# Gathering the up rows and the down rows of the picked experts separately, up rows two picks ahead

## The chip, the cores and the metric

One Trainium2 chip, one of its cores. The metric is the device time of one execution in microseconds (us), from the kernel's start to its end on that core. Lower is better. Engines are named as the profile names them: PE (TensorE), DVE (VectorE), ACT (ScalarE), POOL (GpSimd), SP (SyncE). A core has 16 DMA engines that all queues share.

## What is computed

A two-layer backbone over 256 latent and 256 context tokens of width 1024, all in float32. Each layer is a token mixer (pooling in layer 0, gated DeltaNet in layer 1) followed by PEER, a retrieval of experts. The change touches PEER only:

```
s1, i1 = top_k(scores of key half 1, 16);  s2, i2 = top_k(scores of key half 2, 16)
sc, pos = top_k(all 256 sums s1 + s2, 16)            # per token and head, 8 heads
eidx = the 8 * 16 = 128 experts of a token, gate = softmax(sc) per head
act  = gelu(einsum('td,ted->te', x, u_tab[eidx]), exact)   # one dot product of 1024 per pick
y    = einsum('te,ted->td', gate * act, v_tab[eidx])       # weighted sum of down rows
```

`u_tab` holds the up rows and `v_tab` the down rows, 16384 experts of 1024 floats each. PEER runs three times: for the latents of layer 0, for the context of layer 0, for the latents of layer 1 (the context of layer 1 needs none).

## The kernel before

PEER is written once per engine as `sparse_peer(g, ...)`, and g = 0, 1, 2 are its three runs. Tokens lie on the 128 partitions, so 256 tokens are two tiles (`NT` = 2). A **pick** i of a run is one column of the expert table for one tile: 128 tokens, each with its own expert. A run has `NPICK` = 2 x 8 x 16 = 256 picks; 16 in a row, with one head and one tile, form a **unit**. Over all runs a pick has the number n = 256 g + i.

What happens to a pick:

- POOL, `gather_rows` (L1513 to L1522): an indirect DMA fetches, for each partition, the row of its expert from `experts0` or `experts1`. A row of these tables is the up row with the down row behind it, 2048 floats or 8 KB, so a gather moves 128 x 8 KB = 1.05 MB into slot n mod 6 of `rows_uv` (`ROW_RING` = 6 slots, each with an up half `[:, 0]` and a down half `[:, 1]`). Before it POOL waits for `row_used` >= n - 5, that is until PE is done with the pick that had the slot before, and at the first pick of a unit for `picked` too.
- DVE, `dot(i)` (L1101 to L1107): waits for `row_in` of the slot, multiplies the up half with the tokens, which lie in PSUM (`h_tok`, the program's names are pG and pS), and sums along the row. The product is written over the up half. It counts up `dotted`.
- ACT (L589 to L598): gelu of the dot (L592), the gates on a diagonal (L576), and that times gelu (L598) into one of 4 slots of `diags`.
- PE (L1736 to L1742): waits for `diag_ready`, multiplies the diagonal with the two halves of 512 columns of the down row (L1740, each recorded as two), accumulates in PSUM `pY`, and counts up `row_used`.

The order on each engine is written out by hand. Between the dots DVE carries the routing of the next unit (L1025 to L1093, in the first nine picks of a unit) and in runs 0 and 1 parts of the adaLN projection (`mod_dot`, L1115 and L1118), whose tiles of 0.5 MB SP fetches at L491. In the first 40 picks of a run PE computes ten of the sixteen query blocks (L1666 to L1668), whose weights SP fetches too (L482).

Nothing but the ring of six slots and the units' `picked` sets when a gather is issued. The two tables are put together on the host, in `kernel`, L2105 and L2106.

Of the kernel before, what the change touches and what calls it, by code (L numbers as in the profile page):

```python
# [30 lines left out]
U32 = mybir.dt.uint32  # L31
# [14 lines left out]
HEADS = 8  # L46
TOPK = 16
NKEYS = 128
NT = T // P
# [30 lines left out]
NPICK = NT * HEADS * TOPK  # L80
ROW_RING = 6
DIAG_RING = 4
QUEUED = 6


def build(nc, a, out):
    ctx = ExitStack()
    with ctx:
# [3 lines left out]
        def sem(name):  # L92
            return ctx.enter_context(nc.semaphore(name))
# [241 lines left out]
        picked = sem("picked")  # L335
        row_in = [sem(f"row_in{i}") for i in range(ROW_RING)]
        dotted = sem("dotted")
# [524 lines left out]
        def _(ve):  # L862
# [189 lines left out]
            def sparse_peer(g, k0, after=None):  # L1052
# [47 lines left out]
                def dot(i):  # L1100

                    n = n0 + i
                    x = rows_uv[n % ROW_RING][:, 0]
                    if i % (NPICK // NT) == 0:
                        ve.wait_ge(h_tokens, NT * g + NT * i // NPICK + 1)
                    ve.wait_ge(row_in[n % ROW_RING], 16 * (n // ROW_RING + 1))
                    v.scalar_tensor_tensor(x, h_tok[NT * i // NPICK], 1.0, x, ALU.mult, ALU.mult, accum_out=dots[:, i:i + 1]).then_inc(dotted, 1)  # L1107
# [390 lines left out]
        def _(pool):  # L1498
            g_ = nc.gpsimd
# [12 lines left out]

            def gather_rows(g, table):  # L1513

                for i in range(NPICK):
                    n = NPICK * g + i
                    if i % TOPK == 0:
                        pool.wait_ge(picked, NT * HEADS * g + i // TOPK + 1)
                    if n >= ROW_RING:
                        pool.wait_ge(row_used, n - ROW_RING + 1)  # L1520
                    g_.indirect_dma_start(rows_uv[n % ROW_RING].rearrange("p a d -> p (a d)"), None, table,  # L1521
                                          bass.IndirectOffsetOnAxis(expert[:, i:i + 1].bitcast(U32), 0)).then_inc(row_in[n % ROW_RING], 16)  # L1522

            keys_of(0, 1)
            gather_rows(0, a["experts0"])
            gather_rows(1, a["experts0"])
            for dst, src in ((cw, a["conv_wT"]), (w_ab, a["w_abT"]), (ab_c[:, 0:2], a["ab_rows"]),
# [37 lines left out]
            keys_of(1, 6)  # L1565
            gather_rows(2, a["experts1"])


        @block.tensor
        def _(pe):  # L1570
# [123 lines left out]
            def sparse_peer(g, k0, e0, split):  # L1694
# [38 lines left out]
                for i in range(NPICK):  # L1733
                    n = NPICK * g + i
                    r, k = divmod(i, NPICK // NT)
                    pe.wait_ge(diag_ready, n + 1)  # L1736
                    if g < 2 and r and k == 0:
                        pe.wait_ge(std_ready, 4 + g)
                    for hf in range(2):
                        mm = t_.matmul(pY[:, 2 * r + hf, :], diags[:, i % DIAG_RING], rows_uv[n % ROW_RING][:, 1, GRP * hf:GRP * hf + GRP],  # L1740
                                       start=(k == 0), stop=(k == NPICK // NT - 1), skip_group_check=True)
                    mm.then_inc(row_used, 1)  # L1742
                    j = QUEUED + i // 4
                    if j < NQ and i % 4 == 1:
                        q_block(j)
                    if i == 2:
                        scores(QUEUED // 2 - 1)
                    if j < NQ and i % 8 == 7:
                        scores(j // 2)
                    if i == 4 * (NQ - QUEUED) + 4:  # L1750
                        transposed_h(1)
                    if g < 2 and i == 60:
                        pe.wait_ge(scores_read, HEADS * (g + 1))
                        norm(3 + g)
# [360 lines left out]
```

## Time and profile before

| | us |
|---|---|
| median of 3 runs (lowest, highest) | 2808.68 (2807.44, 2816.37) |
| the profiled execution, its own time | 2813.33 |
| its span, first to last instruction | 2810.9 |
| PE busy | 2223.3 (79%) |
| DVE busy | 2051.2 (73%) |
| ACT busy | 1077.9 (38%) |
| POOL busy | 900.7 (32%) |
| bytes moved by DMA | 923.04 MB, 328 GB/s over the span |

The page cuts the span into 40 slices of 70 us. The three PEER runs fill slices 2 to 12, 12 to 22 and 30 to 39; what lies between the second and the third is the DeltaNet mixer. A queue's share is the time that its packets took, as a share of 16 engines' time; where packets of one engine overlap at their ends it can come out a little over 1. The busy time of POOL in a gather is the time in which it writes the descriptors of the transfer, not the transfer.

### The profile page before, as it was taken

Reading aid. Unit: us, or ns where it says so; the run is one execution under the profiler, and the core shown is the slowest. Engines: PE = TensorE matmul, PEld = TensorE weight load, DVE = VectorE, ACT = ScalarE, POOL = GpSimd, SP = SyncE. Lnnn points to the kernel's source line nnn. Section 1 sums busy time; section 2 is a strip of 40 time slices with the busy share of each in tenths; the row PEclk is TensorE's granted clock in tenths of the full one; section 3 lists DMA queues with packets and bytes.
Section 4 is the critical chain, followed back from the end, with each engine's and each line's share of the span. In section 5 each row is a group of like instructions: output and inputs, shape, how many; then the busy total and the mean of one; then the engine's idle time right before and its main releaser. Section 6 shows DMA issues by size and latency. Waiting matters only on the chain.

```text
span 2810.9 us, 35336 instructions
## 1 busy us (share of the span) xinstructions
PE 2223.3 (79%) x11070; PEld 1181.5 (42%) x11070; DVE 2051.2 (73%) x6274; ACT 1077.9 (38%) x2999; POOL 900.7 (32%) x855
## 2 busy tenths in 40 slices
PE   8878876777776897777777789988987987777777
PEld 4644322222224452222222289977774532222222
DVE  5767888887876778777777677567566777877785
ACT  5534343333332444333333355421233433333333
POOL 0033343333331233333333356301212333333332
PEclk9989999999998999999999999999988999999999
DMA  8489999999995999999999934200037999999997
GB/s 337 159 354 368 413 396 420 413 407 417 404 422 214 388 386 397 404 402 408 403 416 415 421 126 146 73 3 2 17 113 300 376 421 421 417 414 413 411 412 307
DMA packets 142253, 923.04 MB, mean 328 GB/s; under 512 B 16416, under 2 KB 16576, under 8 KB 42880
## 3 DMA queue, kind: packets, MB, share of 16 engines
q0 software_dynamic: 111552, 809.64, 70.6%
q1 hardware_dynamic: 30528, 111.31, 10.9%
q8 instruction: 82, 1.34, 0.2%
q14 instruction: 91, 0.75, 0.1%
HBM read 919.83 MB, written 1.06 MB: 328 GB/s over the span
## 4 chain that ended last, share of the span: by engine, by line
DVE 33%; DMA 27%; PE 23%; issue 11%; ACT 4%; POOL 2%; SPq 0%; DVEq 0%; POOLq 0%; ACTq 0%
DMA buf<-in_experts,buf 21%; DVE buf L1107 12%; PE pY L1740 8%; DMA g<-in_mod_tiles 6%; PE pY L1816 3%; DVE buf L1077 2%; PE pS L1816 2%; DVE buf L1074 2%; PE pG L1816 1%; DVE g L1115 1%; DVE buf L1076 1%; PE pS L1666 1%; POOL lo L1540 1%; PE pS L1667 1%; PE pS L1668 1%
## 5 line engine op out<-in xcount | busy, mean ns | idle before, releaser
L1740 PE MATMUL pY<-buf 128*128 128x512 f32 x3072 | 1518.7, 625 | 507.7 <-ACT buf L598 491.9
L1521 POOL DMA_INDIRECT buf<-in_experts,buf x768 | 743.5, 968 | 1440.3 <-PE pY L1740 1301.5
L1740 PEld LDWEIGHTS pY<-buf 128*128 128x128 f32 x3072 | 542.6, 193 | 1445.6 <-ACT buf L598 1005.4
L592 ACT ACTIVATE buf<-buf 128x1 f32<-128x1 f32 x768 | 154.9, 202 | 1259.8 <-DVE buf L1107 1254.5
L1107 DVE SCALAR_TENSOR_TENSOR buf<-pS,buf 128x1024 f32<-128x1024 f32 x384 | 467.7, 1223 | 182.9 <-DMA buf<-in_experts,buf 172.5
L1107 DVE SCALAR_TENSOR_TENSOR buf<-pG,buf 128x1024 f32<-128x1024 f32 x384 | 465.7, 1222 | 133.1 <-DMA buf<-in_experts,buf 126.1
L576 ACT ACTIVATE buf<-ident,buf 128x128 f32<-128x128 f32 x768 | 296.4, 386 | 17.6 <-DVE buf L1093 17.6
L598 ACT ACTIVATE buf<-buf 128x128 f32<-128x128 f32 x768 | 296.3, 386 | 0.1
L1540 POOL TENSOR_TENSOR lo<-raw,hi 128x1024 fp32r<-128x1024 f32 x48 | 116.2, 2432 | 139.2 <-ACT hi L545 139.0
L1666 PE MATMUL pS<-h_hi,hi 128*128 128x256 f32 x480 | 151.1, 315 | 8.9 <-DVE h_lo L1480 6.0
L1667 PE MATMUL pS<-h_lo,hi 128*128 128x256 f32 x480 | 137.4, 286 | 0.0
L1668 PE MATMUL pS<-h_hi,lo 128*128 128x256 f32 x480 | 137.3, 286 | 0.0
L1115 DVE SCALAR_TENSOR_TENSOR g<-g,gated 128x1024 f32<-128x1024 f32 x56 | 68.5, 1223 | 86.3 <-DMA g<-in_mod_tiles 86.3
L1004 DVE TENSOR_TENSOR lo<-raw,hi 128x1024 fp32r<-128x1024 f32 x56 | 68.5, 1225 | 80.7 <-ACT hi L545 80.6
L1666 PE MATMUL pY<-h_hi,hi 128*128 128x256 f32 x352 | 103.2, 293 | 10.9 <-DVE buf L1195 5.7
L545 ACT CAST hi<-raw 128x1024 fp32r<-128x1024 f32 x104 | 107.6, 1038 | 0.0
L1667 PE MATMUL pY<-h_lo,hi 128*128 128x256 f32 x352 | 101.5, 288 | 0.0
L1668 PE MATMUL pY<-h_hi,lo 128*128 128x256 f32 x352 | 101.4, 288 | 0.0
L1666 PEld LDWEIGHTS pS<-h_hi,hi 128*128 128x128 f32 x480 | 93.8, 195 | 17.7 <-issue 17.6
L1195 DVE SCALAR_TENSOR_TENSOR buf<-pY,buf 128x254 f32 (+1 forms) x160 | 75.4, 480 | 32.0 <-DVE buf L1195 20.5
L1667 PEld LDWEIGHTS pS<-h_lo,hi 128*128 128x128 f32 x480 | 93.7, 195 | 7.5 <-issue 7.4
L1668 PEld LDWEIGHTS pS<-h_hi,lo 128*128 128x128 f32 x480 | 93.6, 195 | 0.0
(284 smaller groups left out, 2585.2 us busy)
## 6 DMA issues: line engine op xcount, KB each, us to landing
raw<-in_blocks SPq DMA_DIRECT2D x104, 512.0 KB, 3.6
g<-in_mod_tiles SPq DMA_DIRECT2D x56, 512.0 KB
buf<-in_experts,buf POOLq DMA_INDIRECT x768
raw<-in_mod_wT SPq DMA_DIRECT2D x20, 512.0 KB, 9.5
buf<-in_mod_wT SPq DMA_DIRECT2D x20, 512.0 KB, 8.2
buf<-in_window SPq DMA_DIRECT2D x2, 1024.0 KB, 11.7
buf<-in_keysT POOLq DMA_DIRECT2D x2, 1024.0 KB, 5.9
buf<-in_ctxT SPq DMA_DIRECT2D x1, 1024.0 KB, 10.1
```

Of the source, the lines that this page charges most:

```text
L545: s.copy(hi[slot][:, :, :], raw[slot][:, :, :]).then_inc(hi_ready, 1)
L576: s.activation(gate_id[:, i % DIAG_RING], ident[:, :], ACT.Copy, scale=val[:, i:i + 1]).then_inc(gate_steps, 1)
L592: s.activation(acts[:, i:i + 1], dots[:, i:i + 1], ACT.Gelu).then_inc(gate_steps, 1)
L598: s.activation(diags[:, i % DIAG_RING], gate_id[:, i % DIAG_RING], ACT.Copy, scale=acts[:, i:i + 1]).then_inc(diag_ready, 1)
L1107: v.scalar_tensor_tensor(x, h_tok[NT * i // NPICK], 1.0, x, ALU.mult, ALU.mult, accum_out=dots[:, i:i + 1]).then_inc(dotted, 1)
L1521: g_.indirect_dma_start(rows_uv[n % ROW_RING].rearrange("p a d -> p (a d)"), None, table, bass.IndirectOffsetOnAxis(expert[:, i:i + 1].bit ...
L1540: g_.tensor_tensor(lo[slot][:, :, :], raw[slot][:, :, :], hi[slot][:, :, :].bitcast(F32), ALU.subtract).then_inc(lo_ready, 1)
L1666: t_.matmul(out, hi[slot][:, c, :], h_hi[:, c, :], start=(c == 0), stop=False)
L1667: t_.matmul(out, hi[slot][:, c, :], h_lo[:, c, :], start=False, stop=False)
L1668: mm = t_.matmul(out, lo[slot][:, c, :], h_hi[:, c, :], start=False, stop=(c == NC - 1))
L1740: mm = t_.matmul(pY[:, 2 * r + hf, :], diags[:, i % DIAG_RING], rows_uv[n % ROW_RING][:, 1, GRP * hf:GRP * hf + GRP], start=(k == 0), stop ...
L1816: return t_.matmul(o, l, x, start=start, stop=stop, skip_group_check=True)
```

## The change

- The two tables become four: `up0`, `down0`, `up1`, `down1`, each with rows of 1024 floats (4 KB).
- A pick has two gathers of 0.52 MB each: `gather_up` into the up half of the slot and `gather_down` into the down half, each with its own semaphore per slot (`up_in`, `down_in`).
- `gather_up` waits for `dotted` (the dot of the pick six before), `gather_down` for `row_used` as before.
- POOL issues them in the order up(i), down(i - 2).
- The dot waits for `up_in`, the matmul for `diag_ready` and now `down_in`.

```diff
@@ constants
 ROW_RING = 6
+UP_LEAD = 2
@@ DVE, dot(i)
-                    ve.wait_ge(row_in[n % ROW_RING], 16 * (n // ROW_RING + 1))
+                    ve.wait_ge(up_in[n % ROW_RING], 16 * (n // ROW_RING + 1))
@@ POOL
-            def gather_rows(g, table):
-
-                for i in range(NPICK):
-                    n = NPICK * g + i
-                    if i % TOPK == 0:
-                        pool.wait_ge(picked, NT * HEADS * g + i // TOPK + 1)
-                    if n >= ROW_RING:
-                        pool.wait_ge(row_used, n - ROW_RING + 1)
-                    g_.indirect_dma_start(rows_uv[n % ROW_RING].rearrange("p a d -> p (a d)"), None, table,
-                                          bass.IndirectOffsetOnAxis(expert[:, i:i + 1].bitcast(U32), 0)).then_inc(row_in[n % ROW_RING], 16)
+            def gather_up(g, table, i):
+                n = NPICK * g + i
+                if i % TOPK == 0:
+                    pool.wait_ge(picked, NT * HEADS * g + i // TOPK + 1)
+                if n >= ROW_RING:
+                    pool.wait_ge(dotted, n - ROW_RING + 1)
+                g_.indirect_dma_start(rows_uv[n % ROW_RING][:, 0], None, table,
+                                      bass.IndirectOffsetOnAxis(expert[:, i:i + 1].bitcast(U32), 0)).then_inc(up_in[n % ROW_RING], 16)
+
+            def gather_down(g, table, i):
+                n = NPICK * g + i
+                if n >= ROW_RING:
+                    pool.wait_ge(row_used, n - ROW_RING + 1)
+                g_.indirect_dma_start(rows_uv[n % ROW_RING][:, 1], None, table,
+                                      bass.IndirectOffsetOnAxis(expert[:, i:i + 1].bitcast(U32), 0)).then_inc(down_in[n % ROW_RING], 16)
+
+            def gather_rows(g, up, down):
+
+                for i in range(NPICK + UP_LEAD):
+                    if i < NPICK:
+                        gather_up(g, up, i)
+                    if i >= UP_LEAD:
+                        gather_down(g, down, i - UP_LEAD)
@@ PE
                     pe.wait_ge(diag_ready, n + 1)
+                    pe.wait_ge(down_in[n % ROW_RING], 16 * (n // ROW_RING + 1))
@@ host
-        "experts0": f(np.concatenate([x["peer_u"][0], x["peer_v"][0]], 1)),
+        "up0": f(x["peer_u"][0]),
+        "down0": f(x["peer_v"][0]),
```

POOL at the start of run 0, before: one gather for a pick, of 2048 floats for each partition; the first six wait for no slot.

```order
L1521 DMA buf<-in_experts,buf 128x2048 [waits picked]
L1521 DMA buf<-in_experts,buf 128x2048 x5
L1521 DMA buf<-in_experts,buf 128x2048 [waits row_used] x10
L1521 DMA buf<-in_experts,buf 128x2048 [waits row_used,picked]
L1521 DMA buf<-in_experts,buf 128x2048 [waits row_used] x15
```

The same place after (here L1521 is the up gather, L1528 the down gather):

```order
L1521 DMA buf<-in_up,buf 128x1024 [waits picked]
L1521 DMA buf<-in_up,buf 128x1024 x2
L1528 DMA buf<-in_down,buf 128x1024
L1521 DMA buf<-in_up,buf 128x1024
L1528 DMA buf<-in_down,buf 128x1024
L1521 DMA buf<-in_up,buf 128x1024
L1528 DMA buf<-in_down,buf 128x1024
L1521 DMA buf<-in_up,buf 128x1024
L1528 DMA buf<-in_down,buf 128x1024
L1521 DMA buf<-in_up,buf 128x1024 [waits dotted]
L1528 DMA buf<-in_down,buf 128x1024
```

Three up gathers stand ahead of the first down gather, and from there up and down alternate; from the seventh pick each waits for its own reader, the up gather for DVE and the down gather for PE.

PE at the first two picks of run 0, before; the rows from L1666 are a query block:

```order
L1740 MATMUL pY<-buf 128x512 [waits diag_ready]
L1740 MATMUL pY<-buf 128x512
L1740 MATMUL pY<-buf 128x512 [waits diag_ready]
L1740 MATMUL pY<-buf 128x512
L1666 MATMUL pS<-h_hi,hi 128x256 [waits evacuated,lo_ready]
```

and after:

```order
L1756 MATMUL pY<-buf 128x512 [waits down_in0,diag_ready]
L1756 MATMUL pY<-buf 128x512
L1756 MATMUL pY<-buf 128x512 [waits down_in1,diag_ready]
L1756 MATMUL pY<-buf 128x512
L1681 MATMUL pS<-h_hi,hi 128x256 [waits evacuated,lo_ready]
```

No instruction of PE has moved; its first matmul of a pick has a second wait.

## Rows read from the trace of the kernel before

**Rows 1.** The page, part 2: slices of 70 us, DMA and its rate

```profile
DMA  8489999999995999999999934200037999999997
GB/s 337 159 354 368 413 396 420 413 407 417 404 422 214 388 386 397 404 402 408 403 416 415 421 126 146 73 3 2 17 113 300 376 421 421 417 414 413 411 412 307
```

**Rows 2.** The page, part 5: costliest groups; count, busy us, mean ns, idle before

```profile
L1740 PE MATMUL pY<-buf 128*128 128x512 f32 x3072 | 1518.7, 625 | 507.7 <-ACT buf L598 491.9
L1521 POOL DMA_INDIRECT buf<-in_experts,buf x768 | 743.5, 968 | 1440.3 <-PE pY L1740 1301.5
L1107 DVE SCALAR_TENSOR_TENSOR buf<-pS,buf 128x1024 f32<-128x1024 f32 x384 | 467.7, 1223 | 182.9 <-DMA buf<-in_experts,buf 172.5
```

**Rows 3.** Windows, the three PEER runs: length, PE, PEld, DVE, ACT, POOL, clock, DMA, GB/s

```profile
146.00:300.00 154.00, 128.93 (x515) 74.19 (x516) 107.10 (x349) 64.60 (x189) 51.62 (x54) 0.96 0.95 381
300.00:853.00 553.00, 409.22 (x834) 144.01 (x832) 450.76 (x1438) 201.12 (x670) 202.59 (x203) 0.99 1.01 411
897.00:1050.00 153.00, 129.49 (x516) 74.63 (x517) 108.49 (x359) 64.92 (x189) 51.22 (x54) 0.96 0.96 385
1050.00:1605.00 555.00, 410.17 (x817) 150.61 (x815) 418.91 (x1380) 197.56 (x655) 193.99 (x201) 0.95 1.00 408
2127.00:2300.00 173.00, 149.57 (x559) 82.47 (x560) 129.06 (x438) 72.02 (x220) 61.32 (x65) 0.96 0.97 390
2300.00:2792.00 492.00, 381.34 (x779) 132.55 (x778) 362.86 (x1237) 185.91 (x630) 180.22 (x192) 1.00 1.00 413
```

**Rows 4.** Source L1521 in each run: durations ns min/median/max, first and last start

```profile
L1521 POOL DMA_INDIRECT buf<-in_experts,buf x256: 932/937/2715, 146.0 to 845.1; - x128
...
L1521 POOL DMA_INDIRECT buf<-in_experts,buf x256: 932/937/1951, 896.6 to 1607.3; - x128
...
L1521 POOL DMA_INDIRECT buf<-in_experts,buf x256: 935/937/1952, 2126.6 to 2781.7; - x128
```

**Rows 5.** DMA, 1560 to 1600 us, where only gathers run

```profile
DMA packets 2313, 16.85 MB, mean 421 GB/s; under 512 B 256, under 2 KB 256, under 8 KB 256
...
q0 software_dynamic: 2311, 16.84, 101.2%
```

**Rows 6.** DMA, 6 to 12 us, then 34 to 42 us: 4 KB packets of weights

```profile
DMA packets 682, 2.48 MB, mean 414 GB/s; under 512 B 76, under 2 KB 76, under 8 KB 682
...
q1 hardware_dynamic: 682, 2.48, 101.8%
...
DMA packets 895, 3.26 MB, mean 408 GB/s; under 512 B 101, under 2 KB 101, under 8 KB 894
```

**Rows 7.** Timeline of POOL: start, duration, [idle before <- what ended it]

```profile
2130.44 0.94 POOL L1521 DMA_INDIRECT buf<-in_experts,buf  x1 [0.30 <-issue]
2131.68 0.94 POOL L1521 DMA_INDIRECT buf<-in_experts,buf  x1 [0.30 <-issue]
...
2423.17 0.94 POOL L1521 DMA_INDIRECT buf<-in_experts,buf  x1 [2.21 <-issue]
2424.42 0.94 POOL L1521 DMA_INDIRECT buf<-in_experts,buf  x1 [0.30 <-issue]
...
842.59 1.30 POOL L1521 DMA_INDIRECT buf<-in_experts,buf  x1 [1.55 <-PE pY L1740]
```

**Rows 8.** Timeline of all engines, last picks of run 2

```profile
2781.70 0.94 POOL L1521 DMA_INDIRECT buf<-in_experts,buf  x1 [1.56 <-PE pY L1740]
...
2789.74 1.22 DVE L1107 SCALAR_TENSOR_TENSOR buf<-pS,buf 128x1024 f32<-128x1024 f32 x1 [1.24 <-DMA buf<-in_experts,buf]
...
2792.19 1.22 DVE L1107 SCALAR_TENSOR_TENSOR buf<-pS,buf 128x1024 f32<-128x1024 f32 x1 [1.22 <-DMA buf<-in_experts,buf]
...
2794.14 1.98 PE L1740 MATMUL pY<-buf 128*128 128x512 f32 x4 [0.31 <-ACT buf L598]
```

**Rows 9.** Timeline of DVE, run 0, dots of one unit amid its routing

```profile
609.26 1.22 DVE L1107 SCALAR_TENSOR_TENSOR buf<-pS,buf 128x1024 f32<-128x1024 f32 x1 [0.70 <-DMA buf<-in_experts,buf]
...
612.79 1.22 DVE L1107 SCALAR_TENSOR_TENSOR buf<-pS,buf 128x1024 f32<-128x1024 f32 x1 [1.05 <-DMA buf<-in_experts,buf]
```

More of the change, by code:

```diff
@@ L335, in build @@
         picked = sem("picked")
-        row_in = [sem(f"row_in{i}") for i in range(ROW_RING)]
+        up_in = [sem(f"up_in{i}") for i in range(ROW_RING)]
+        down_in = [sem(f"down_in{i}") for i in range(ROW_RING)]
         dotted = sem("dotted")
@@ L1511, in keys_of @@
                 pool.dma_start(keys, a["keysT"][layer]).then_inc(keys_in, 16)
-            def gather_rows(g, table):
-                for i in range(NPICK):
-                    n = NPICK * g + i
-                    if i % TOPK == 0:
-                        pool.wait_ge(picked, NT * HEADS * g + i // TOPK + 1)
-                    if n >= ROW_RING:
-                        pool.wait_ge(row_used, n - ROW_RING + 1)
-                    g_.indirect_dma_start(rows_uv[n % ROW_RING].rearrange("p a d -> p (a d)"), None, table,
-                                          bass.IndirectOffsetOnAxis(expert[:, i:i + 1].bitcast(U32), 0)).then_inc(row_in[n % ROW_RING], 16)
+            def gather_up(g, table, i):
[18 more added lines that the diff above has]
+                        gather_down(g, down, i - UP_LEAD)
             keys_of(0, 1)
-            gather_rows(0, a["experts0"])
-            gather_rows(1, a["experts0"])
+            gather_rows(0, a["up0"], a["down0"])
+            gather_rows(1, a["up0"], a["down0"])
             for dst, src in ((cw, a["conv_wT"]), (w_ab, a["w_abT"]), (ab_c[:, 0:2], a["ab_rows"]),
@@ L1565, in _ @@
             keys_of(1, 6)
-            gather_rows(2, a["experts1"])
+            gather_rows(2, a["up1"], a["down1"])
         @block.tensor
@@ L2104 @@
         "blocks": f(np.concatenate([queries[0], blocks_of(x["dn_w_in"][0][:, :4 * D]), blocks_of(x["dn_w_out"][0]), queries[1]])),
-        "experts0": f(np.concatenate([x["peer_u"][0], x["peer_v"][0]], 1)),
-        "experts1": f(np.concatenate([x["peer_u"][1], x["peer_v"][1]], 1)),
+        "up0": f(x["peer_u"][0]),
+        "down0": f(x["peer_v"][0]),
+        "up1": f(x["peer_u"][1]),
+        "down1": f(x["peer_v"][1]),
     }
```

## The prediction

> **What bounds the kernel now.** I read the slices first. From slice 2 to 22 and again from 31 to 38, the DMA digit is 9 nearly throughout, at 354 to 422 GB/s, with one dip between runs 0 and 1 [rows 1]. The busy shares alone would have pointed to PE (79%) and DVE (73%), so the next view is the windows by PEER run. There the DMA share is 1.00 to 1.01 in the long late part of each run, and 0.95 to 0.97 in the first part, where PE also computes query blocks; PE is busy 74 to 78% of the late parts and DVE 74 to 82% [rows 3]. A share of about 1.01 is a full one: it is what the stretch from 1560 to 1600 us shows, with nothing but gathers, at 421 GB/s [rows 5]. A gather moves 1.049 MB, so at 421 GB/s it needs 2.49 us. The last two dots of run 2, 2789.74 and 2792.19, start 2.45 us apart and each follows a wait for its gather [rows 8].
>
> Two large waits in the profile must not mislead. POOL is idle 1301.5 us for PE before its gathers, and PE 491.9 us for ACT's diagonals [rows 2]. Both are ring waits behind a full DMA queue. The last gather is issued at 2781.70 and its dot starts at 2792.19, 10.5 us later: about four gathers' time, of which its own transfer is 2.5. So POOL's issue is several us early, and a slot freed sooner only makes the queue longer.
>
> In numbers: 768 gathers x 1.0486 MB = 805.3 MB, 1913 us at 421 GB/s. The three runs last, from first to last gather, 699.1, 710.7 and 655.1 us, together 2064.9 [rows 4]; the difference to 1913 is mostly the query weights and adaLN tiles, which share the same DMA engines, and slower stretches.
>
> **The change, part by part.**
>
> *1. The same bytes in packets half as large.* This is the term that decides. Every row of 8 KB becomes two of 4 KB. The nearest rows for 4 KB packets at full DMA are the weight loads at the start: 414 GB/s from 6 to 12 us and 408 from 34 to 42, where all but one of the packets are under 8 KB [rows 6]. Against 421 that is 1.7% and 3.2% slower. A second way: from 1560 to 1600 the 2311 packets of the gather queue took 101.2% of 16 x 40 us = 647.7 us, and 256 of them are the tiny completion writes, so an 8 KB packet took at most 647.7 / 2055 = 0.315 us [rows 5]. From 6 to 12, 101.8% of 96 us = 97.7 us over 682 - 76 = 606 gives 0.161 us for a 4 KB one, twice that is 0.322, 2.3% more [rows 6]. I take 2.6% of 1913 us = **+50 us**. Bounds: 1.7% gives +32, 4% (the 3.2% of the second window, and twice as many completions) +77. These are contiguous loads and not gathers of single rows, so below zero can't be shut out; the case has its own place below.
>
> The Trainium skill ("DMA: Bandwidth & Descriptors", Why small descriptors are slow) gives a fixed cost of about 3 cycles for each packet beside one for each 32 bytes. An estimate by that page: 8192/32 + 3 = 259 cycles against 2 x 131 = 262, 1.2% more, +22 us in place of +50. The sum here goes by the rows, which show a larger loss.
>
> *2. Twice as many gathers on POOL.* When nothing holds it, POOL issues a gather every 1.24 us: 0.94 busy and 0.30 between [rows 7]. The number of rows fetched, 128, is the same, so I take 0.94 for a half gather too. Two are 2.49 us for a pick, 637 us for 256 picks, against 699, 711 and 655 us that the runs last now [rows 4]. It fits, barely in run 2. Today POOL is busy a third of the time [rows 3] and any delay on it is made good at twice the DMA's pace; afterwards it is about as fast as the DMA and makes good almost nothing. Two delays are seen: POOL is held for 1.4 to 3.7 us by no semaphore at all, six times in 768 gathers (2.21 us at 2423 is one), and a gather beside two adaLN products lasts 1.30 instead of 0.94 [rows 7]. If the first goes with the number of gathers, there are six more of some 2.5 us, 15 us in all. The queue of several us hides part of it; I take half, **+8 us**, bounds 0 and +15 (and a rival if a half gather costs more).
>
> *3. Earlier slots and the lead.* In the first parts of the runs DMA is at 0.95, 0.96 and 0.97 where 1.01 is full: 0.06 x 154 + 0.05 x 153 + 0.04 x 173 = 24 us in which it idles [rows 3]. There PE is behind with query blocks, `row_used` comes late and the ring is full. An up half is now freed by DVE, which is not behind, but POOL reaches up(i) only after down(i - 3), which waits for PE as before. So at most three halves, 1.57 MB or 3.7 us of DMA time, can be fetched ahead of a blocked down gather, and POOL then needs 2.49 us for each pick to fill up. I take 3 us a run, **-9**, bounds 0 and -24.
>
> The routing makes DVE late by up to a pick: two dots in a row start 3.53 us apart [rows 9]. Its cover now is the DMA queue, since the DMA rate does not fall there (411 GB/s for the whole late part of run 0 [rows 3]); with the up row some 5 us earlier it has more cover, but there is nothing to gain behind a full DMA. What is late next after any stall that goes is always the same transfer.
>
> *4. The new waits.* `gather_up` waits for the dot of the pick six before. Behind it on POOL stands down(i - 2), whose matmul PE waits for. In the steady state up(j + 2) lands a half gather before down(j), its dot takes 1.22 us, and the matmuls of j take 1.98 us after down(j) [rows 8]; so `dotted` comes first and costs 0. If DVE is late by a routing step (1 us), it still comes about first. `picked` for a unit's first up row lies on DVE ahead of the dot that this gather waits for anyway: 0. The second wait on PE is for a down row; PE is busy 1.98 of some 2.6 us: 0.
>
> *5. The tail of each run.* Today the last gather is followed by dot, gelu and diagonal, 1.95 us from 2792.19 to 2794.14, then matmuls [rows 8]. Afterwards the last transfer is a down row whose diagonal is ready. 1.7 us less, three times, **-5 us**.
>
> **The sum**: 50 + 8 - 9 - 5 = +44 us on the profiled execution's 2813.3 (span 2810.9 and 2.4 around it), 2857. The median of the runs is 4.6 us below that execution, so I forecast 2853. Its own range is 2832 to 2885: the low end from +32 + 0 - 9 - 0 = +23, the high end from +77 + 8 - 9 - 0 = +76.
>
> **The rivals.**
>
> *A. The lead and the separate slots pay, the packets cost nothing: faster.* If a 4 KB row gathered at random moves as fast as half an 8 KB row, the 24 us of idle DMA [rows 3] and the 5 us of tails are there to win: 2808.7 - 24 - 5 = 2780, with half of the idle time 2792. It decides at a packet price of 14 us, 0.7%, at which the sum is zero. For it: idle time ends for PE 1301.5 us in all [rows 2], and nothing in the trace shows a gather of 4 KB rows. Against it: both stretches with 4 KB packets are below 421 GB/s [rows 6].
>
> *B. POOL becomes the bound.* If a half gather takes 1.40 us with its gap instead of 1.24, two are 2.80 a pick and 717 us a run, against 699, 711 and 655: 18 + 6 + 62 = 86 us more, 2895. It decides at 655 / 512 = 1.28 us in run 2 and 1.37 in run 0. For it: gathers of 1.30 + 0.30 = 1.60 us do occur [rows 7], and the mean over all is 0.968, not 0.937 [rows 2]. Against it: in run 2 the median is 0.937 and no adaLN product runs beside it [rows 4].
>
> *C. The packet price is smaller, near 1.2%.* Then +22 + 8 - 9 - 5 = +16 with the same other terms, 2825 (the page's rule above gives this share as well); with the -24 of step 3 it is 2810, no change. For it: 414 GB/s is only 1.7% down. Against it: 408.
>
> *D. The change does not give a lead.* POOL issues in one order, so a down gather blocked on PE also holds the up rows, and with POOL full neither gets ahead. Steps 3 and 5 fall away: 2808.7 + 50 + 8 = 2867.
>
> **How the numbers follow.** Forecast 0.50, A 0.15, B 0.13, C 0.12, D 0.10. The likeliest is 2853. A measurement of this kernel tells 0.3%, about 8.4 us, from no change. Faster by more than that: A, 0.15. Within: a part of C and of the forecast's low end, 0.08. Slower: 0.77. The range is 2800 to 2900: it leaves out A (0.15) and the upper part of B (0.05).
>
> **What would show it.** Step 1: in a stretch of run 2 with gathers alone the DMA share stays at 1.00 or 1.01 but the rate is 405 to 415 GB/s, not 421; a pick takes 2.53 to 2.59 us. Step 2: `gather_up` and `gather_down` have a median of 0.94 us, POOL is busy 1.44 to 1.5 ms in gathers and its idle time before them falls from 1440 to some 700 us; where it idles for nothing, the DMA rate dips. Step 3: the first windows of the runs at a DMA share of 0.97 or more. Step 4: DVE's dots wait for up rows, PE for down rows, POOL still for both readers. Step 5: the last matmuls start right after the last transfer. The prediction is wrong if the rate with gathers alone is 420 or more (then A), or if POOL's gathers stand back to back while DMA falls below 0.97 in the late windows (then B).

## The result and the profile after

| kernel | median us | runs | profiled run, span |
|---|---|---|---|
| before | 2809.97 | 4 | 2813.3, 2810.9 |
| changed | 2855.25 (2854.16 to 2857.78) | 4 | 2855.51, 2853.6 |

The ratio is 1.0159, 95% interval 1.014 to 1.0178: slower by 1.6%. A second set of runs (e5_after_again below) gave 1.0141, 1.0125 to 1.0156.

The page of the changed kernel, part 2 and part 5, answers to [rows 1, 2]:

```profile
DMA  8489999999994999999999934100038999999997
GB/s 320 169 351 375 403 385 411 411 410 411 405 404 181 401 384 388 412 411 411 411 411 409 374 119 148 60 2 2 24 111 322 375 409 409 409 409 407 402 406 280
...
L1756 PE MATMUL pY<-buf 128*128 128x512 f32 x3072 | 1502.4, 615 | 557.0 <-DMA buf<-in_down,buf 486.9
...
L1521 POOL DMA_INDIRECT buf<-in_up,buf x768 | 748.2, 974 | 436.5 <-issue 166.8
L1528 POOL DMA_INDIRECT buf<-in_down,buf x768 | 744.2, 969 | 292.1 <-issue 160.0
```

The slices of run 2 stood at 411 to 421 GB/s before and stand at 402 to 409 now. POOL issues 1536 gathers of the old length, and its idle time before them has fallen from 1440.3 to 728.6 us. PE now waits mostly for down rows (486.9 us) where it waited for ACT (491.9 us).

Gathers alone, 2480 to 2520 us, answer to [rows 5] (packets and bytes; then the gather queue's share of 16 engines):

```profile
DMA packets 4489, 16.37 MB, mean 409 GB/s; under 512 B 499, under 2 KB 499, under 8 KB 4486
...
q0 software_dynamic: 4486, 16.33, 102.5%
```

Two picks of that stretch, from the timeline of all engines (start, duration, [idle before <- what ended it]):

```profile
2498.14 0.94 POOL L1528 DMA_INDIRECT buf<-in_down,buf  x1 [0.38 <-PE pY L1756]
2498.47 1.95 PE L1756 MATMUL pY<-buf 128*128 128x512 f32 x4 [0.61 <-DMA buf<-in_down,buf]
...
2499.38 0.93 POOL L1521 DMA_INDIRECT buf<-in_up,buf  x1 [0.30 <-issue]
...
2499.64 1.23 DVE L1109 SCALAR_TENSOR_TENSOR buf<-pG,buf 128x1024 f32<-128x1024 f32 x1 [1.33 <-DMA buf<-in_up,buf]
2500.70 0.94 POOL L1528 DMA_INDIRECT buf<-in_down,buf  x1 [0.39 <-PE pY L1756]
...
2501.03 1.95 PE L1756 MATMUL pY<-buf 128*128 128x512 f32 x4 [0.61 <-DMA buf<-in_down,buf]
```

A pick takes 2501.03 - 2498.47 = 2.56 us; 1.0486 MB at 421 GB/s were 2.49. The DMA queue is full at 102.5%, and PE waits for the down row. POOL is close behind: two gathers and their two gaps are 2.49 us, and of the 0.38 us that it waits for PE 0.30 is the gap that every gather has, so it has some 0.08 us a pick to spare. What shows that it doesn't hold the pick up is that a gather lands 13.0 us (median of this stretch) after its issue, about five picks. The bytes are the same and move more slowly, and [rows 6] have the same rates, 408 and 414 GB/s, for 4 KB packets that SP issued and not POOL.

The windows of the three runs, each from its first gather, with the lengths of [rows 3] for the heads (length, PE, PEld, DVE, ACT, POOL, clock, DMA share, GB/s):

```profile
149.00:303.00 154.00, 129.91 (x517) 74.72 (x518) 112.07 (x377) 65.82 (x194) 104.84 (x109) 0.95 0.98 384
303.00:866.00 563.00, 405.31 (x827) 143.73 (x827) 447.50 (x1410) 199.94 (x664) 404.74 (x404) 0.98 1.02 405
912.00:1065.00 153.00, 129.30 (x516) 74.28 (x516) 111.37 (x373) 65.62 (x192) 102.60 (x108) 0.96 0.98 384
1065.00:1632.00 567.00, 399.79 (x826) 140.46 (x824) 425.92 (x1372) 199.20 (x661) 397.63 (x408) 1.00 1.02 407
2155.00:2328.00 173.00, 147.69 (x556) 80.84 (x556) 131.32 (x439) 71.90 (x223) 123.18 (x129) 0.96 0.99 388
2328.00:2834.00 506.00, 379.80 (x778) 131.80 (x779) 364.37 (x1237) 185.78 (x629) 360.04 (x384) 1.00 1.01 403
```

In the heads the DMA share rose from 0.95, 0.96 and 0.97 to 0.98, 0.98 and 0.99, but the rate did not: 381, 385, 390 GB/s before, 384, 384, 388 now. A share in time counts the slower packets as more work; whether a head moved faster is read from the GB/s alone.

**Where the 42.7 us between the two spans are.** Starts of the gathers in the two traces (of a split pick, its down gather) give for picks 64 to 255 of run 2 482.0 us before and 494.2 now: 0.064 us a pick, 2.6%. Carried over to all 768 picks that is 49.3 us, the price of the packets. In the later parts of the other runs (picks 96 to 255), where 160 picks should cost 10.3 us more, the difference is only 5.2 (428.0 to 433.2) and 3.9 us (436.2 to 440.1), so 11.5 us of the price came back there. From the first gather to the start of the last matmul the runs grew by 12.0, 5.8 and 14.9 us, 32.7 in all; the rest, 49.3 - 11.5 - 32.7 = 5.1 us, was won in heads and tails. The other 10 us of the span lie in stretches that the change doesn't touch: start to first gather 146.0 to 149.2, last matmul of run 1 to the first gather of run 2 505.4 to 512.2 us.

### The profile page after: what moved, and what is told of

It reads as the page before. It is cut to its first block, busy times and chain, and to the rows that moved or that the text cites. A ratio compares the mean times of both kernels' runs of the same rounds, so it can differ in the third digit from the quotient of the medians.

```text
span 2853.6 us, 36870 instructions
## 1 busy us (share of the span) xinstructions
PE 2214.8 (78%) x11070; PEld 1174.8 (41%) x11070; DVE 2060.9 (72%) x6274; ACT 1076.4 (38%) x2999; POOL 1649.7 (58%) x1623
## 4 chain that ended last, share of the span: by engine, by line
DMA 31%; DVE 23%; PE 21%; POOL 12%; issue 12%; ACT 2%; DVEq 0%; SPq 0%; POOLq 0%; ACTq 0%
DMA buf<-in_up,buf 16%; DMA buf<-in_down,buf 13%; DVE buf L1109 8%; PE pY L1756 5%; POOL buf L1521 5%; POOL buf L1528 5%; PE pY L1832 3%; PE pS L1832 2%; DVE buf L1079 2%; PE pG L1832 1%; DVE buf L1076 1%; POOL lo L1555 1%; PE pS L1681 1%; DMA g<-in_mod_tiles 1%; PE pS L1682 1%
## 5 line engine op out<-in xcount | busy, mean ns | idle before, releaser
L1756 PE MATMUL pY<-buf 128*128 128x512 f32 x3072 | 1502.4, 615 | 557.0 <-DMA buf<-in_down,buf 486.9
L1756 PEld LDWEIGHTS pY<-buf 128*128 128x128 f32 x3072 | 530.9, 191 | 1490.1 <-issue 1102.7
L1521 POOL DMA_INDIRECT buf<-in_up,buf x768 | 748.2, 974 | 436.5 <-issue 166.8
L1528 POOL DMA_INDIRECT buf<-in_down,buf x768 | 744.2, 969 | 292.1 <-issue 160.0
L578 ACT ACTIVATE buf<-ident,buf 128x128 f32<-128x128 f32 x768 | 296.5, 386 | 17.6 <-DVE buf L1095 17.6
L1683 PE MATMUL pS<-h_hi,lo 128*128 128x256 f32 x480 | 137.3, 286 | 0.0
L547 ACT CAST hi<-raw 128x1024 fp32r<-128x1024 f32 x104 | 107.6, 1038 | 0.0
L1683 PE MATMUL pY<-h_hi,lo 128*128 128x256 f32 x352 | 101.0, 287 | 0.0
L1681 PEld LDWEIGHTS pS<-h_hi,hi 128*128 128x128 f32 x480 | 93.7, 195 | 17.6 <-issue 17.1
L1683 PEld LDWEIGHTS pS<-h_hi,lo 128*128 128x128 f32 x480 | 93.6, 195 | 0.0
## 6 DMA issues: line engine op xcount, KB each, us to landing
buf<-in_up,buf POOLq DMA_INDIRECT x768, 12.6
buf<-in_down,buf POOLq DMA_INDIRECT x768, 12.6
```

What stands on the lines that cost most here:

```text
L578: s.activation(gate_id[:, i % DIAG_RING], ident[:, :], ACT.Copy, scale=val[:, i:i + 1]).then_inc(gate_steps, 1)
L1521: g_.indirect_dma_start(rows_uv[n % ROW_RING][:, 0], None, table, bass.IndirectOffsetOnAxis(expert[:, i:i + 1].bitcast(U32), 0)).then_inc( ...
L1528: g_.indirect_dma_start(rows_uv[n % ROW_RING][:, 1], None, table, bass.IndirectOffsetOnAxis(expert[:, i:i + 1].bitcast(U32), 0)).then_inc( ...
L1681: t_.matmul(out, hi[slot][:, c, :], h_hi[:, c, :], start=(c == 0), stop=False)
L1683: mm = t_.matmul(out, lo[slot][:, c, :], h_hi[:, c, :], start=False, stop=(c == NC - 1))
```

## The experiments

Ratios are to the kernel before, run beside each on the same chip; phases and rates are those of one profiled execution of each kernel. "Head" is the window of 154, 153 or 173 us after the first gather of run 0, 1 or 2.

**One part alone: the split, the readers, the lead.**

```diff
-UP_LEAD = 2
+UP_LEAD = 0
 # gather_up, in e1_split_only alone
-pool.wait_ge(dotted, n - ROW_RING + 1)
+pool.wait_ge(row_used, n - ROW_RING + 1)
```

> Only the split of the tables: two gathers of 4 KB rows for each pick, up(i) then down(i) with no lead, and both wait for row_used as the one gather did. Packet theory (the 4 KB packets cost, POOL is hidden): the whole loss of the change is here and what the lead and the separate slots gave, 5 to 10 us, is missing: 2855 to 2865, DMA at 409 GB/s in stretches with gathers alone. POOL theory (the second issue costs): the same time or more, but with DMA rates that dip where POOL stands back to back. Lead theory (the lead gives back 20 us or more of a larger loss): 2875 or more.

> As the change, with up gathers not ahead of the down gathers (lead 0), but each half still freed by its own reader. Packet theory: between the split alone and the change, 2855 to 2862. Lead theory: 10 us or more above the change, since PE then waits for dot, gelu and diagonal after each landing again. If only the separate slots matter: equal to the change, 2855.

```diff
-UP_LEAD = 2
+UP_LEAD = 4
```

> As the change, with up gathers four picks ahead. Packet theory: DMA stays the limit, 2855 within 5 us; more is fetched ahead of a blocked down gather, so the DMA share in the first 150 us of a run may rise by 0.01 or 0.02, and the tail gets longer, since PE has more down rows in a row to work off at 1.95 us each while they land every 1.28 us. Lead theory: a further gain of 5 us or more.

Measured: split alone 2850.85 us, 1.0136 (1.0122 to 1.0151); with own readers and lead 0 2848.08, 1.0124 (1.0109 to 1.0139); the change, lead 2, 1.0159; lead 4 2903.12, 1.031 (1.0295 to 1.0326). All three miss what was expected: the first two came out below their ranges and below the change, and lead 4 far above. From pick 64 to 255 of run 2 the four take 496.0, 494.6, 494.2 and 494.6 us: the price of the packets is there with the split alone and no lead alters it. By their times own readers are not told from the split alone. The lead doesn't pay, and four picks of it cost 1.9% against none. So what the lead costs lies in the heads and just behind them. The rate of run 0's head is 381 GB/s before, 385 with lead 0, 384 with lead 2 and 348 with lead 4. With lead 2 the runs, from first gather to last matmul, are 2.5, 3.1 and 1.7 us longer than with lead 0. POOL's waits in the first head show that a lead of two only moved them: 19.9 us for PE and 6.0 for DVE at lead 0, 0.9 and 23.1 at lead 2.

**POOL loaded, with whole rows.** A TENSOR_TENSOR of 128x256 on POOL ahead of every gather of the kernel before.

```diff
+if n:
+    pool.wait_ge(extra_done, n)
+g_.tensor_tensor(extra, twice, twice, ALU.add).then_inc(extra_done, 1)
 g_.indirect_dma_start(rows_uv[n % ROW_RING]...
```

> The kernel before (8 KB rows, one gather for a pick) with a useless sum of 128x256 floats on POOL ahead of each gather, about as long as a second gather would be there (0.95 to 1.5 us and the gap before it). No DMA is added. Packet theory: POOL has room, 2810 to 2820. POOL theory: as slow as the change, 2845 to 2860.

Measured: 2842.43 us, 1.0099 (1.0082 to 1.0116), with these groups on its page:

```profile
L1527 POOL TENSOR_TENSOR buf<-ident 128x256 f32<-128x256 f32 x768 | 498.1, 649 | 825.6 <-PE pY L1747 679.9
L1528 POOL DMA_INDIRECT buf<-in_experts,buf x768 | 762.8, 993 | 122.4 <-POOL buf L1527 34.4
```

That lies between the two expectations. Picks 64 to 255 of run 2 take 481.7 us (482.0 before) and picks 96 to 255 of run 0 427.3 (428.0), so there the added POOL work cost nothing; in run 1 they take 442.3 (436.2). The heads fell to 369, 370 and 379 GB/s, from 381, 385 and 390. But DVE's busy time rose with it, from 2051 to 2101 us (2061 in the changed kernel), and e2_lead0, where POOL's gathers alone take longer than sum and gather here, has 385 GB/s in its head. So this run doesn't price a second gather in the heads; it priced another load. It leaves step 2 to the trace of the changed kernel.

**The changed kernel again, and PE's side work moved by the lead.** Why should a lead harm the heads? In the first 40 picks DVE, ACT and PE pass the query blocks to each other at fixed pick numbers of each engine's program (and other pieces up to pick 76): ACT splits the weights of a later block (L547) at its pick i, PE computes a block at its pick i, and ACT copies that out (L564) at its pick i + 1. With a lead DVE and ACT come to their pick earlier than PE to its, and ACT stands still until PE's block is there, with the diagonals of the next picks behind that copy. This is what e5_realign tries: all of PE's side work stands two picks earlier.

```diff
-j = QUEUED + i // 4
-if j < NQ and i % 4 == 1:
-    q_block(j)
+for s in ((0, 1, 2) if i == 0 else (i + 2,)):
+    j = QUEUED + s // 4
+    if j < NQ and s % 4 == 1:
+        q_block(j)
...
```

> The changed kernel itself once more, beside the kernels of this call. Two questions. First, against lead 0 with own readers (e2_lead0, ratio 1.0124 of the kernel before): if a lead of two picks costs time by itself, this run has again a ratio of about 1.015 to 1.016, some 7 to 10 us above e2_lead0; if the 7 us between them were drift, it comes to 1.012 or 1.013. Second, the stretches that the change doesn't touch (start to the first gather, last matmul of the second run to the first gather of the third): before 146.0 and 505.4 us, after 149.2 and 512.2 us. If those 10 us belong to the kernel, they return here (over 148 and over 510); if they are scatter between executions, one of the two is back within 2 us of before's.

> The changed kernel (lead 2) with PE's side work of a run (the q blocks, the scores, the second transposed_h, the mean of the next norm) placed two picks earlier in PE's order, so that it again stands at the pick that DVE and ACT have reached with their part of it. Theory of the hand-overs: a lead lets DVE run two picks ahead of PE in the row work, while the side work is handed over at fixed pick numbers on all three, so the three wait for each other in the first 76 picks; with PE's part moved the heads come back to lead 0 (first 64 picks of the third run 173 us as in e2_lead0 against 177.0 in the changed kernel; first 96 of the first run 272 against 277.5), in all 7 to 12 us less than the changed kernel, ratio to the kernel before about 1.012. Rival: the lead costs in the heads because up rows are put on the queue ahead of the down rows that PE waits for, or because DVE's work ahead takes a shared port from others; then the move gives nothing (within 3 us of the changed kernel) or, as PE's q blocks then wait for weights that are not yet split, it costs some us more.

Measured: again 2852.34 us, 1.0141 (1.0125 to 1.0156); moved 2833.80, 1.0064 (1.005 to 1.0078). The stretches that the change doesn't touch came out at 146.3 and 509.9 us in the first; over the other kernels looked at they range from 146.0 to 149.4 and from 505.4 to 511.0. So the 3 us at the start are scatter; whether a few of the 7 us between runs 1 and 2 belong to the change stays open. The intervals of lead 0 (1.0124) and of this one overlap.

The move gave 18.5 us, more than the 7 to 12 expected. The heads of e5_realign, windows with the same columns as above:

```profile
149.00:303.00 154.00, 132.95 (x525) 77.03 (x526) 117.65 (x401) 67.24 (x198) 107.65 (x113) 0.94 1.01 399
...
903.00:1056.00 153.00, 132.89 (x523) 76.74 (x524) 115.99 (x394) 67.02 (x199) 108.41 (x112) 0.94 1.01 398
...
2134.00:2307.00 173.00, 149.16 (x560) 83.80 (x560) 131.60 (x441) 73.69 (x227) 125.09 (x131) 0.94 1.00 393
```

384, 384, 388 GB/s became 399, 398, 393; in the stretch behind the first head, 325 to 420 us, 386 became 400. The waits of the first head (waiter, what it waited for: us, times, longest) of the changed kernel:

```profile
PEld pY L1756 <- ACT buf L600: 47.5, 28, 19.6
...
DVE lo L1006 <- ACT hi L547: 28.2, 10, 6.0
...
PE pY L1756 <- ACT buf L600: 12.0, 18, 1.3
...
ACT g L564 <- PE pS L1683: 11.4, 5, 4.0
```

and of e5_realign:

```profile
DVE lo L1006 <- ACT hi L547: 18.6, 10, 2.5
...
PEld pY L1756 <- ACT buf L600: 6.7, 8, 1.9
PE pY L1726 <- ACT g L564: 4.1, 2, 2.8
...
ACT g L564 <- PE pS L1683: 2.6, 1, 2.6
...
PE pY L1756 <- ACT buf L600: 1.4, 3, 0.8
```

ACT's wait for the blocks (pS L1683) fell from 11.4 to 2.6 us, DVE's for ACT's split from 28.2 to 18.6, and PE's for diagonals from 12.0 to 1.4. The 47.5 us of PEld hold one wait of 19.6 us ahead of the first pick, which the other list has under another name, so its fall to 6.7 overstates the gain.

**Is it the match, or would the move help anyone?** The same move in the kernel before, at lead 0, and by four picks at lead 4.

```diff
 # e9: the kernel before, moved by 2;  e10: UP_LEAD = 0, moved by 2;  e11: UP_LEAD = 4 and
-for s in ((0, 1, 2) if i == 0 else (i + 2,)):
+for s in (range(5) if i == 0 else (i + 4,)):
```

> The kernel before, whole rows and one gather a pick, with the same move of PE's side work two picks earlier as in e5_realign. There it gave back 18.5 us of the changed kernel, 9.4 + 5.0 + 3.7 us of it in the three runs. If the hand-over trouble comes from the lead of two picks alone, the kernel before has none to give back and stays within 3 us (ratio 0.999 to 1.001), or loses a few us since q blocks then wait for their split weights. Rival: DVE is a pick or two ahead of PE in any case (dot, gate, diagonal, matmul follow each other), so the hand-overs at fixed pick numbers cost the kernel before as well; then its heads fall too, by 2 to 5 us a run (first 96 picks of the first run 271 to 267, first 64 of the third 173 to 171), and it comes to 2800 to 2808 us, ratio 0.995 to 0.998, the fastest so far.

> Lead 0 with own readers (e2_lead0) with PE's side work two picks earlier. With e2_lead0, the changed kernel and e5_realign this makes four kernels: lead 0 or 2, PE's side work at its place or moved. If a lead has a worth of its own that only the hand-overs hid, this is slower than e5_realign (ratio 1.0064) by 3 to 8 us, at 1.008 to 1.010, still a little below e2_lead0 (1.0124). If the lead is worth nothing and the move is everything, it is at e5_realign's 1.006 or below it.

> Lead 4 (e3_lead4, ratio 1.031) with PE's side work four picks earlier. If the hand-overs at fixed pick numbers make what a lead costs in the heads, moving PE's part by the lead takes away most of e3_lead4's 50 us above the changed kernel: 2830 to 2860 us, ratio 1.006 to 1.014, picks 64 of the third run at 175 to 179 us instead of 188. Rival: with four of six slots' upper halves ahead, ring and queue are too short whatever the order (a down gather waits behind up gathers that wait for DVE), then it stays over 2880 us.

| | as it stood | moved by 2 (lead 4: by 4) |
|---|---|---|
| whole rows | 1 | 1.0065 (1.0051 to 1.0079) |
| split, lead 0 | 1.0124 (1.0109 to 1.0139) | 1.0145 (1.0125 to 1.0164) |
| split, lead 2 | 1.0159, again 1.0141 | 1.0064 (1.005 to 1.0078) |
| split, lead 4 | 1.031 (1.0295 to 1.0326) | 1.012 (1.0104 to 1.0136) |

The move makes the kernels without a lead slower or leaves them where they are, and those with one faster, with lead 4 by 1.9%, 53 us. My expectations for whole rows and for lead 0 were misses: I had not thought that the move costs 18 us where it doesn't belong, and had put lead 0 near or below 1.010. Lead 4 came inside its range in time; its pick 64 of run 2, at 179.2 us, just did not (175 to 179). The waits of the first head show the two sides of one hand-over. Whole rows, moved:

```profile
PEld pY L1711 <- ACT g L562: 15.3, 3, 5.1
PE pY L1711 <- ACT g L562: 12.8, 3, 4.3
```

Lead 4, not moved:

```profile
DVE lo L1006 <- ACT hi L547: 39.3, 10, 8.5
ACT g L564 <- PE pS L1683: 26.0, 7, 7.7
```

With PE's part too early, PE stands 12.8 us for ACT's copy of the block; with it too late, ACT stands 26.0 us for PE. The kernel before has 7.3 us of the second, lead 0 the same. The granted clock of the heads fell with the move too, to 0.93, 0.89 and 0.92 with whole rows (0.96 in all three before); how much of the 18 us is the clock's isn't told apart. The rates of the first head follow: 381 GB/s before and 366 moved; 384 and 399 at lead 2; at lead 4 these two, first not moved, then moved:

```profile
146.00:300.00 154.00, 119.55 (x461) 67.59 (x462) 103.25 (x338) 63.01 (x183) 92.94 (x98) 0.92 0.93 348
```

```profile
149.00:303.00 154.00, 129.26 (x516) 77.72 (x516) 115.78 (x399) 67.52 (x198) 104.98 (x110) 0.92 0.99 388
```

Against lead 0, each at the better of the two places tried (1.0124 and 1.0064), a lead of two is worth 0.6%, 17 us. In the change the hand-overs eat it. More lead is not worth more: lead 4, moved, stands at 1.012 like lead 0, and no run shows why.

**Is the queue ever short?** The prediction held that behind a full queue an earlier slot gives nothing. Five slots for rows in the kernel before:

```diff
-ROW_RING = 6
+ROW_RING = 5
```

> The kernel before with five slots for rows instead of six. It asks what a slot is worth, since the prediction held that in the later part of each run the DMA queue is always full, so that a slot that comes free earlier gives nothing. If that holds, five slots still leave 3 to 4 gathers on the queue and the later parts keep 2.49 us a pick (picks 96 to 255 of the first run 428 us, of the second 436 us, picks 64 to 255 of the third 482 us, each within 2 us); only the heads grow, by 5 us each at most: 2815 to 2828 us in all. Rival: the queue of before runs dry about once in 64 picks (the traffic falls to 115 GB/s for about a us at 1107 us of the profiled run), which is why splitting gave back half of its packet price in the later parts of the first two runs; then one slot less makes these dips longer and more of them, the later parts of the first two runs grow by 5 to 20 us each, and the total is over 2835 us.

Measured: 2875.11 us, 1.0206 (1.0186 to 1.0226), 59 us more. About half of it lies in the heads. But the later parts grew too: run 0 from 428.0 to 433.7, run 1 from 436.2 to 443.8, run 2 (picks 64 to 255) from 482.0 to 499.6 us, 30.9 in all; the 17.6 of run 2 neither side had expected. This is run 2, where the kernel before has 415 GB/s at a share of 1.01:

```profile
2330.00:2790.00 460.00, 346.39 (x699) 120.85 (x698) 337.27 (x1182) 168.91 (x569) 164.14 (x175) 0.99 1.00 399
```

So a slot is worth much, also where the share reads 1.00. An average hides short dips. Taken microsecond by microsecond, this window has 55 of 460 below 350 GB/s, with six slots 16. In run 1 of the kernel before two such microseconds stand right behind POOL's longest stall, the 3.66 us ahead of the gather at 1106.34 (the next microsecond has 197 GB/s):

```profile
1107.00:1108.00 1.00, 0.73 (x2) 0.00 (x0) 1.00 (x1) 0.00 (x0) 0.28 (x1) 1.00 0.28 115
...
1150.00:1300.00 150.00, 108.96 (x213) 39.90 (x212) 115.49 (x394) 54.10 (x176) 51.04 (x54) 0.94 1.01 406
1300.00:1500.00 200.00, 147.63 (x286) 54.43 (x285) 146.51 (x478) 67.38 (x229) 69.81 (x72) 0.93 1.00 407
```

406 and 407 where 421 is full. The changed kernel, in the same stretches, is at its own full rate:

```profile
1150.00:1300.00 150.00, 104.14 (x214) 36.00 (x213) 118.37 (x411) 51.46 (x173) 109.96 (x111) 1.00 1.03 411
1300.00:1500.00 200.00, 138.18 (x284) 47.71 (x282) 152.83 (x501) 70.27 (x233) 137.73 (x142) 1.00 1.03 411
```

Counted in the later parts of runs 0 and 1 (400 us each), with DVE's wait for adaLN tiles (`g` from `in_mod_tiles`) in the second:

| | below 350 GB/s, 450 to 850 | below 350 GB/s, 1100 to 1500 | DVE waits for tiles, 1100 to 1500, us |
|---|---|---|---|
| before, six slots | 21 | 46 | 78.2 |
| before, five slots | 33 | 48 | 32.0 |
| split alone | 17 | 11 | 8.0 |
| lead 0, own readers | 6 | 5 | 5.9 |
| changed | 3 | 13 | 20.8 |

In run 0 the dips of the kernel before come in groups some 42 us apart, one to a unit of 16 picks, and so they do in run 2. There a group can be followed: the dots amid the routing start up to 3.3 us apart (2480.72, 2483.94, 2487.27), POOL waits 2.28 and 2.78 us for PE at 2488.30 and 2492.02, and the rate is low between 2494 and 2501. The split alone keeps most of the dips of run 0, own readers take most of them away. In run 1 DVE also waits for adaLN tiles that share the DMA engines, and the split alone takes most dips away: a tile landed 8.0 to 8.2 us after its issue amid gathers of whole rows (e9_before_moved, e12_split_heads, e6_ring5) and 6.7 amid gathers of halves (split alone, lead 0, changed). The granted clock there rose as well, from 0.93 and 0.94 to 1.00, as cause or as effect.

This is what is known of the 11.5 us that came back. By the same sum it is 3.7 us with the split alone, 6.1 with own readers, 7.8 in e5_realign, and 11.5 and 10.3 in the two profiles of the changed kernel. The last step is in run 1 and no run explains it. Seven slots were not tried.

**How far are the others behind the queue?** The changed kernel without the gathers of down rows.

```diff
-if i >= UP_LEAD:
+if g == 0 and UP_LEAD <= i < UP_LEAD + ROW_RING:
     gather_down(g, down, i - UP_LEAD)
 # PE
-pe.wait_ge(down_in[n % ROW_RING], 16 * (n // ROW_RING + 1))
+pe.wait_ge(down_in[n % ROW_RING], 16)
```

> The changed kernel with the gathers of down rows left out but for the first six (so PE multiplies by rows that stay; the output is not the reference's). The queue then moves 0.52 MB for a pick instead of 1.05 MB, and POOL issues one gather for a pick. It shows how far the other engines are behind the queue. If the rows' traffic bounds the later parts alone, a pick goes from 2.56 us to what PE needs, 1.8 to 2.0 us (two matmuls at about 0.98 us each), so picks 64 to 255 of the third run take 350 to 390 us instead of 494; the heads, where PE, DVE and ACT do the side work, fall from 177 us to 150 to 170 us. In all 2430 to 2520 us. If DVE, ACT and PE were coupled so tightly that they were nearly the bound already, the later parts stay over 430 us and the whole over 2620 us.

Measured: 2520.86 us, 0.8955 (two executions), at the upper end of what was expected. Picks 64 to 255 of run 2 take 374.3 us, 1.96 a pick. PE again waits for ACT and hardly for a row (page), but in that stretch DVE is the busiest, 94% against PE's 90% (window), and ACT waits 174.0 us for DVE:

```profile
L1756 PE MATMUL pY<-buf 128*128 128x512 f32 x3072 | 1435.9, 609 | 296.0 <-ACT buf L600 275.7
...
2110.00:2450.00 340.00, 305.89 (x683) 125.57 (x682) 319.13 (x1169) 162.48 (x544) 157.33 (x168) 1.00 0.79 262
```

So in run 2 DVE, PE and ACT stand 0.6 us a pick behind the rows' traffic. This kernel takes a gather off POOL as well, so by itself it doesn't tell the transfers from POOL's issue; the 13.0 us on the queue above do. In the head of run 0 half the traffic saves little: the up gather of pick 64 stands at 169.0 us after the first, against 177.3 in the changed kernel. There the engines' own work is nearly as long.

**A version from the findings.** Whole rows where DMA is full, and the split with lead 2 and moved side work only for the first 96 picks of runs 0 and 1, whose heads it sped up. A third table on the device holds the whole rows of the first layer as well.

```diff
+HEAD = (96, 96, 0)
+for i in range(HEAD[g] + UP_LEAD if HEAD[g] else 0):
+    if i < HEAD[g]:
+        gather_up(g, up, i)
+    if i >= UP_LEAD:
+        gather_down(g, down, i - UP_LEAD)
+for i in range(HEAD[g], NPICK):
+    ...   # whole rows, as before
 # PE: down_in is waited for only at split picks; the side work
-for s in (range(3) if i == 0 else (i + 2,)):
+for s in (i,) if g == 2 else range(3) if i == 0 else (i + 2,):
```

> A kernel put together from the findings, to see whether it beats the kernel before: rows are split, with a lead of two picks and PE's side work moved two picks earlier, only for the first 96 picks of the first two runs; all other picks, and the whole third run, are gathered as in the kernel before (whole rows, packets of 8 KB). The findings add up so: in e5_realign gather 96 stood at 269.7 and 267.9 us of the first two runs, in the kernel before at 271.0 and 274.5, so the heads gain 1.3 + 6.6 us; the later parts and the third run are those of the kernel before. So 8 us less, 2805 us, ratio 0.997 (0.996 to 0.999). Rival: the later part of the second run was faster after a late head and slower after an early one in every kernel so far (the sum to pick 255 moved less than the head), as the dips of the queue in it come from stretches where DVE does two units' work; then the head's gain of the second run is given back and the ratio is 0.999 to 1.001. If a change from split to whole rows in the stream has a price of its own, it is over 1.001.

Measured: 2802.33 us against 2814.14, ratio 0.9957 (0.9945 to 0.9969): 0.4% faster than the kernel before, a little more than the expected 0.996 to 0.999, and faster than the changed one. Windows of run 0's head, run 0's later part and run 1's head:

```profile
149.00:303.00 154.00, 131.64 (x524) 76.15 (x524) 116.18 (x397) 67.40 (x199) 109.03 (x112) 0.95 1.01 397
893.00:1046.00 153.00, 131.87 (x523) 76.31 (x524) 116.02 (x396) 67.26 (x199) 106.77 (x112) 0.95 1.01 399
...
303.00:850.00 547.00, 404.51 (x827) 142.82 (x826) 443.52 (x1390) 198.50 (x658) 244.20 (x241) 0.99 1.01 412
```

The heads run at 397 and 399 GB/s (381 and 385 in [rows 3]) and the later part at the 412 of whole rows. The last gathers of runs 0 and 1 come 6.8 and 7.5 us earlier after the first than before, that of run 2 0.7 later. The rival that run 1 gives its head's gain back did not come: its picks 96 to 255 take 435.3 us (436.2 before).

## Why the prediction held, and which steps did not

The forecast was 2853 us and the measurement 2855. The kernel is slower for the reason named, the price of the packets, and that term had its size. That the sum came within 2 us is luck. Forecast and found, on the profiled executions: packets +50 and +49.3; stalls +8 and nothing seen; heads -9 and -3.1; tails -5 and -2; given back in the later parts, not forecast, -11.5; longer stretches that the change doesn't touch, not forecast, +10. That is +44 against +42.7. Of the last 10 us the second profile of the same kernel shows 4.8, and its span is 38.0 us above before's.

- **Step 1, packets**, is confirmed in size: +50 taken, 49.3 by the gathers of run 2, the rate of gathers alone 421 to 409 GB/s, a pick 2.56 us. Only the share was to stay at 1.00 or 1.01 and read 1.025. The nearest rows, contiguous loads of 4 KB, were a good guide for gathers. Rival C's +22 is too small for this case, and so is rival A's zero. The estimate by the Trainium skill ("DMA: Bandwidth & Descriptors", Why small descriptors are slow) was 1.2%; the trace does not agree, it has 2.6%.
- **Step 2, POOL**: lengths (median 937 ns for both halves), busy time (748.2 + 744.2 = 1492 us, 1.44 to 1.5 ms said) and idle time (728.6, some 700 said) came as worked out, and rival B was wrong. The +8 for stalls failed. Stalls of over 1.2 us that no semaphore explains were 6 with 15.2 us in the trace of before, and are 3 with 4.4 us now; over the other kernels they are 2 to 6 with 768 gathers and 0 to 8 with 1536. So they don't go with the number of gathers. Such a stall is not always free: behind the longest of before the rate fell to 115 and 197 GB/s for two microseconds.
- **Step 3, the lead**, failed in both halves. In the heads I took -9 for a mechanism that exists, but missed the one against it: the side work is handed over at fixed picks. That the gain was there to take shows in e5_realign, whose heads have a share of 1.00 to 1.01. The lead's own worth, some 17 us where the hand-overs are matched, lies inside my bounds (0 to -24); in the change it is gone, and lead 4 is a loss. The trace of before had the hand-overs in it (DVE's wait for ACT's split, 21.5 us in the first head), and I read past them. In the later parts I had said that a slot freed sooner only makes the queue longer, and that DVE's routing costs the queue nothing. With one slot less the later parts take 30.9 us more, and 11.5 us came back in runs 0 and 1; the rate does dip, once in each unit. The sign was there in [rows 3]: 411 and 408 GB/s against 421 at a share of 1.00 to 1.01.
- **Step 4, waits**: PE waits for the down row (486.9 us) and DVE for the up row, and POOL for PE, as said. The waits cost nothing where DMA is full. In the heads `gather_up`'s wait for DVE is not nothing: 23.1 us on POOL in the first, where DVE is itself held by ACT (28.2 us); what it costs there was not measured.
- **Step 5, tails**: -5 said, about -2 found. From the issue of the last gather to the start of the last matmul it was 17.0, 13.9 and 13.8 us before and is 17.5, 12.6 and 12.6 now. The lead leaves three down rows for the end, one landing every 1.28 us where PE needs 1.95 for each, so PE has a queue of its own, in one piece:

```profile
2833.40 5.39 PE L1756 MATMUL pY<-buf 128*128 128x512 f32 x12 [0.54 <-DMA buf<-in_down,buf]
```

- **Rival D**, no lead, gave 2867 and is close to what happened to the lead's gain, but not for its reason: POOL's one order did let up rows ahead.

Open: how much of the 7 us between runs 1 and 2 is the change's, and whether own readers alone make the kernel faster (1.0136 and 1.0124 overlap, though the dips are fewer). The cost of a doubled POOL in the heads was not isolated. No run has packets of 4 KB without more gathers on POOL; that the packets and not POOL make the price rests on the traces.

## What to carry to other kernels

Where DMA bounds, price the size of the packets first, from any full stretch of the trace that has the new size; and use the small ones only in stretches where the engines and not the bytes are late. When one engine is let run ahead of another, everything that the two hand over at fixed places of their programs must move by the same lead, or the gain turns into waits in both directions. Judge whether a queue is full by GB/s against the best stretch with the same packets, and by single microseconds, not by its share of time.

## What was not expected of the hardware

- An indirect gather costs POOL 0.94 us and a gap of 0.30 whether its 128 rows are 4 or 8 KB long.
- Gathered rows of 4 KB move at 409 GB/s and of 8 KB at 421, at shares of 1.025 and 1.01.
- In the same window of run 2 the DMA share is 1.00 at 399 GB/s (five slots) and 1.01 at 415 (six): for whole rows a loss of 4% in rate moves the share by 0.01.
- A 0.5 MB tile on SP's queue landed 8.0 to 8.2 us after its issue amid gathers of 8 KB rows and 6.7 amid gathers of 4 KB rows.
- A TENSOR_TENSOR of 649 ns ahead of each gather on POOL went with 50 us more busy time on DVE; twice the gathers went with 10 us more (2051 to 2061).
